# The search's next candidate by an exclusive-or with a second tensor, and the mask's scaling and causal corner on GpSimd

## The chip, the cores and the metric

The kernel runs on one core of a Trainium2 chip. The metric is the device time of one execution in microseconds (us); the figure used is the median of three runs. The engines are named as in the profile: PE (TensorE), DVE (VectorE), ACT (ScalarE), POOL (GpSimd) and SP (SyncE, which only issues DMAs here).

## What is computed

One layer of a streaming encoder, over a prompt of 2048 tokens and a sample of 32 new tokens with 512 cached ones. The change lies in the attention over the prompt. Each token has eight heads of group A (dense, chunk-causal attention) and eight heads of group B. Group B attends only to the 256 keys that an indexer scores highest for the query:

```python
rel = jax.nn.relu(jnp.einsum('bqhd,bsd->bqhs', iqb, ik).astype(jnp.float32))
score = jnp.einsum('bqh,bqhs->bqs', iwb.astype(jnp.float32) * w_scale, rel)
adm = (qp[:, None] // CHUNK) >= k_chunk[None, :]
score = jnp.where(adm[None], score, -jnp.inf)
top_val, top_idx = lax.top_k(score, topk)
...
s = jnp.where(valid[:, :, None, None, :], s, -jnp.inf)
p = jax.nn.softmax(s, axis=-1).astype(v.dtype)
```

Before this stand a normalisation and one large projection, behind it an output projection and a SwiGLU feed-forward block. All results are float32.

## The kernel before

The program runs in stages with a barrier between them: `project`, `keys_and_sample`, `attend_prompt`, `mix_out`, `ffn`. Only `attend_prompt` is touched. It works on 16 tiles of 128 queries; tile n sees W = 128 (n + 1) keys. A tile has 16 slots, one for each head: h = 0 to 7 of group A, h = 8 to 15 of group B. In every slot PE makes the scores of the next slot (`product`, lines 1667, 1651, 1652), DVE takes them from PSUM with the mask added and the row's extreme noted (`minimum`, line 1917, one instruction for each 1024 keys), ACT takes the exponential (line 1760), PE transposes the result (line 1680) and multiplies with the values (line 1700).

Group B keeps no gathered keys: it runs dense with a mask, `chosen` (bf16), which is 0 for the 256 chosen keys and -1e30 elsewhere. Finding them is the `search` of a tile, all on DVE. It bisects the bit pattern of the 256th highest score: for each of the bits 30 to 0 it compares all W scores with the candidate `cand` and counts the hits (`bit`, line 1948, with an accumulator), writes `miss`, which is the bit's value when too few scores pass and 0 otherwise (line 1949), and lets `advance` (line 1943) form the next candidate: cand xor miss xor the next bit. `cand` and `miss` are one uint32 number for each of the 128 queries. In line 1943 `miss` is a scalar operand read through a pointer. Only the last bit uses an exclusive-or of two tensors (line 1945). Two of the 31 bits are counted on ACT (`ask`, `told`, lines 1953, 1767, 1959); they go through `advance` too. Thus each searched tile has 30 runs of line 1943, one of line 1945 and 29 of lines 1948 and 1949. Tiles 2 to 15 are searched, 14 in all. Every DVE instruction of the search is followed by a wait for its own end (`step`).

When the 31 bits are done, `choose` makes the mask in five parts: `above` (line 1998), `equal` (2002), `count` (2005, a scan), `first` (2008) and `mask` (2012: sum of the two hit patterns; 2013: 1/0 turned into 0/-1e30; 2015: the causal corner, the last 128 columns).

The search of tile n + 1 runs beside the heads of tile n: from slot 2 of tile n to slot 1 of tile n + 1 (16 slots; 20 for the last tile, which ends in its own slot 5). A planner in `search` spreads bits and parts over the slots by cost: 1.06 W + 650 for a bit, 1.15 W, 1.0 W, 2.16 W, 1.15 W, 1.0 W for the five parts. DVE works in program order: in each slot the `minimum` of the next slot, then the planned items.

POOL builds the index scores of tile n + 2 in slots 2 to 14 of tile n: for each of eight index heads and each 512 keys a product (line 1857) and a sum (line 1863), each of two SBUF tensors. It also makes the low halves of two query tiles (lines 1841, 1845) and normalises the output (line 1869). After its work for slot 3 it runs line 1845 (`low_sparse`). POOL has no index work in tiles 14 and 15.

Of the kernel before, what the change touches and what calls it, by code (L numbers as in the profile page):

```python
# [24 lines left out]
ALU = mybir.AluOpType  # L25
# [4 lines left out]
P = 128  # L30
# [3 lines left out]
HA, NOPE, ROPE, VA = 8, 64, 32, 64  # L34
# [20 lines left out]
TP = SEQ // P  # L55
# [6 lines left out]
NEG = -1e30  # L62
# [1453 lines left out]
def attend_prompt(nc, io, scr, kv):  # L1516
# [6 lines left out]
    tiles = [PromptTile(n) for n in range(TP)]  # L1523
    slots = [(n, h) for n in range(TP) for h in range(H)]
    TAIL = 1024
# [3 lines left out]
    with ExitStack() as ctx:  # L1529
        m = Mem(nc, ctx, "at")  # L1530
# [4 lines left out]
        tail = m.sb("tail", [P, TAIL], BF16)  # L1535
        score = [m.sb(f"score{a}", [P, SEQ]) for a in range(2)]
        chosen = m.sb("chosen", [P, SEQ], BF16)
# [17 lines left out]
        cand, miss = su[:, 0:1], su[:, 1:2]  # L1555
# [5 lines left out]
        def tally(name, per):  # L1561
            return Tally(m.sem(name), [per(t) for t in tiles])
# [8 lines left out]
                                         for x in ("index_filled", "relu_done", "rel_weighted", "rel_added"))  # L1571
        t_qbhi, t_qblo = (tally(x, lambda t: 1) for x in ("qb_hi_done", "qb_lo_done"))
        t_iw, t_qihi, t_qilo, t_free = (tally(x, lambda t: int(t.searched)) for x in ("iw_scaled", "qi_hi_done", "qi_lo_done", "score_free"))
        s_vec = m.sem("vector_steps")
        block = ctx.enter_context(nc.Block())

# [4 lines left out]
        def index_tile(n):  # L1581

            t = tiles[n + 2] if n + 2 < TP else None
            return t if t and t.searched else None

        def index_units(s, part):

            n, h = slots[s]
            t = index_tile(n)
            if t is None:  # L1590
                return []
            return share(list(range(HI * t.U)), 3 * (h - INDEX_FROM) + part, 3 * INDEX_SLOTS)
# [239 lines left out]
        @block.gpsimd  # L1832
        def _(pool):
            def weights(n):
                pool.wait_ge(in_iw, 16 * (n - 1))
                t_acc.wait(pool, n, 0)
                pool.tensor_scalar(iws[:, :], iw[:, :], (HI * DI) ** -0.5, None, ALU.mult).then_inc(t_iw.sem, 1)

            def low_index(n):
                t_qihi.wait(pool, n, 1)  # L1840
                pool.tensor_tensor(qi_lo[:, :, :], qi_lo[:, :, :].bitcast(F32), qi_hi[:, :, :].bitcast(F32), ALU.subtract).then_inc(t_qilo.sem, 1)

            def low_sparse(n):
                t_qbhi.wait(pool, n, 1)
                pool.tensor_tensor(qb_lo[:, :, :], qb_lo[:, :, :].bitcast(F32), qb_hi[:, :, :].bitcast(F32), ALU.subtract).then_inc(t_qblo.sem, 1)

            def add(n, q):

                t = tiles[n]
                h, u = q // t.U, q % t.U  # L1850
                a, w = t.units[u]
                if q == 0:
                    t_free.wait(pool, n - 2, int(tiles[n - 2].searched))
                t_relu.wait(pool, n, q + 1)
                r = rel[t_relu.at(n, q) % 2][:, 0:w]
                t_iw.wait(pool, n, 1)
                pool.tensor_tensor(r, r, iws[:, h:h + 1].broadcast_to([P, w]), ALU.mult).then_inc(t_wtd.sem, 1)  # L1857
                t_wtd.wait(pool, n, q + 1)
                if h:
                    t_acc.wait(pool, n, q - t.U + 1)  # L1860
                to = score[n % 2][:, a:a + w]
                base = to if h else tail[:, TAIL - w:TAIL] if u == t.U - 1 else tail[:, 0:w]
                pool.tensor_tensor(to, r, base, ALU.add).then_inc(t_acc.sem, 1)  # L1863

            def normed(n, g):
                t_oev.wait(pool, n, g + 1)
                t_inv.wait(pool, n, g + 1)
                o = out[:, :].rearrange("p (h d) -> p h d", h=HA)
                pool.tensor_tensor(o, o, rinv.unsqueeze(2).broadcast_to([P, HA, VA]), ALU.mult).then_inc(t_norm.sem, 1)

            pool.memset(tail[:, 0:TAIL - P], 0.0).then_inc(s_zero, 1)
            pool.wait_ge(s_const, 64)
            pool.tensor_copy(tail[:, TAIL - P:TAIL], prob[1][:, 0:P]).then_inc(s_zero, 1)
            pool.wait_ge(s_zero, 2)
            for s, (n, h) in enumerate(slots):
                if h == 0 and index_tile(n):
                    weights(n + 2)
                    low_index(n + 2)
                for part in range(3):
                    for q in index_units(s, part):  # L1880
                        add(n + 2, q)
                if h == 3:
                    low_sparse(n)
                if s > HA and h % HA == 2:
                    normed((s - 3) // H, (s - 3) % H // HA)
            normed(TP - 1, 1)

        @block.vector
        def _(dve):
            done = [0]  # L1890

            def step(ins):

                ins.then_inc(s_vec, 1)
                done[0] += 1
                dve.wait_ge(s_vec, done[0])

            def minimum(n, h, c):

                t = tiles[n]  # L1900
                s = n * H + h
                if s >= 2 and c == 0:
                    n2, h2 = slots[s - 2]
                    t_turn.wait(dve, n2, (h2 + 1) * tiles[n2].U)
                scale = -QK ** -0.5 if h < HA else -DH ** -0.5
                a, w = t.chunks[c]
                q = h * t.C + c
                t_fill.wait(dve, n, q + 1)
                if h >= HA and t.searched:
                    mask = chosen[:, a:a + w]  # L1910
                elif c == t.C - 1:
                    mask = tail[:, TAIL - w:TAIL]
                else:
                    mask = tail[:, 0:1].broadcast_to([P, w])
                if c:
                    t_max.wait(dve, n, q)
                dve.tensor_tensor_reduce(prob[h % 2][:, a:a + w], p_s[t_fill.at(n, q) % 2][:, 0:w], mask, scale,  # L1917
                                         half[:, h % 2:h % 2 + 1] if c else 3e38, ALU.add, ALU.min,
                                         negm[:, h:h + 1] if c == t.C - 1 else half[:, h % 2:h % 2 + 1]).then_inc(t_max.sem, 1)

            def search(t):
# [6 lines left out]
                s_, h_ = score[t.n % 2][:, 0:t.W], hit[:, 0:t.W]  # L1928
# [11 lines left out]

                def advance(b):
                    if b:
                        step(dve.tensor_scalar(cand, cand, miss, 1 << (b - 1), ALU.bitwise_xor, ALU.bitwise_xor))
                    else:
                        step(dve.tensor_tensor(cand, cand, miss, ALU.bitwise_xor))

                def bit(b):
                    step(dve.tensor_scalar(h_, s_, cand.bitcast(F32), 0.0, ALU.is_ge, ALU.add, cnt))  # L1948
                    step(dve.tensor_scalar(miss, cnt, TOPK - 0.5, float(1 << b), ALU.is_lt, ALU.mult))
                    advance(b)  # L1950
# [14 lines left out]
                for p in range(t.span):  # L1965
# [3 lines left out]
                    if p in HELPED:  # L1969
                        b = bits.pop(0)  # L1970
                        mine.append(lambda b=b, k=HELPED.index(p): told(b, k))
                        spent += 800
                    while bits or rest:
# [4 lines left out]
                        if bits:  # L1978
                            b = bits.pop(0)
# [8 lines left out]
            def choose(t):  # L1988

                thr = cand.bitcast(F32)
                h_, s_, c_ = hit[:, 0:t.W], score[t.n % 2][:, 0:t.W], chosen[:, 0:t.W]

                def above():
                    step(dve.tensor_scalar(c_, s_, thr, 0.0, ALU.is_gt, ALU.add, cnt))
                    step(dve.tensor_scalar(need, cnt, -1.0, float(TOPK), ALU.mult, ALU.add))

                def equal():
                    step(dve.tensor_scalar(h_, s_, thr, None, ALU.is_equal))

                def count():
                    step(dve.tensor_tensor_scan(s_, h_, h_, 0.0, ALU.add, ALU.max))

                def first():
                    step(dve.scalar_tensor_tensor(h_, s_, need, h_, ALU.is_le, ALU.mult))
                    dve.sem_inc(t_free.sem, 1)

                def mask():
                    step(dve.tensor_tensor(c_, c_, h_, ALU.add))
                    step(dve.tensor_scalar(c_, c_, -1.0, -NEG, ALU.add, ALU.mult))
                    a = t.W - P
                    step(dve.tensor_tensor(chosen[:, a:t.W], chosen[:, a:t.W], tail[:, TAIL - P:TAIL], ALU.min))

                return [(1.15 * t.W, above), (1.0 * t.W, equal), (2.16 * t.W, count), (1.15 * t.W, first), (1.0 * t.W, mask)]

            def inverse(n, g):
                t_exp.wait(dve, n, (g + 1) * HA * tiles[n].C)  # L2020
# [8 lines left out]
            dve.wait_ge(s_const, 64)  # L2029
            dve.wait_ge(s_zero, 2)  # L2030
            minimum(0, 0, 0)
            for s, (n, h) in enumerate(slots):
                nxt = after(s)
# [94 lines left out]
```

## Time and profile before

| what | value |
|---|---|
| median of three runs | 4021.95 us (4019.14 to 4025.28) |
| span of the profiled execution | 4030.5 us, its only time on the page |
| attention over the prompt within it | about 720 to 2206 us |
| DVE busy in the whole span | 2164.7 us, 54% |
| POOL busy in the whole span | 1382.2 us, 34% |

The shares over the whole span say little, since the stages have different limits. The profile can be cut into 40 equal slices of 100.8 us; the attention stage covers slices 8 to 22 (partly). Stretches of time below are in us from the start of the span.

### The profile page before, as it was taken

Reading aid. Unit: us, or ns where it says so; the run is one execution under the profiler, and the core shown is the slowest. Engines: PE = TensorE matmul, PEld = TensorE weight load, DVE = VectorE, ACT = ScalarE, POOL = GpSimd, SP = SyncE. Lnnn points to the kernel's source line nnn. Section 1 sums busy time; section 2 is a strip of 40 time slices with the busy share of each in tenths; the row PEclk is TensorE's granted clock in tenths of the full one; section 3 lists DMA queues with packets and bytes.
Section 4 is the critical chain, followed back from the end, with each engine's and each line's share of the span. In section 5 each row is a group of like instructions: output and inputs, shape, how many; then the busy total and the mean of one; then the engine's idle time right before and its main releaser. Section 6 shows DMA issues by size and latency. Waiting matters only on the chain. (4 is left out here: it accounts for less than half of the span.)

```text
span 4030.5 us, 57699 instructions
## 1 busy us (share of the span) xinstructions
PE 3675.7 (91%) x20367; PEld 2824.8 (70%) x20367; DVE 2164.7 (54%) x4098; ACT 1674.0 (42%) x3126; POOL 1382.2 (34%) x894
## 2 busy tenths in 40 slices
PE   7999978787888888899888898999999999999998
PEld 6777744555565555666566776888788788889986
DVE  4222237499998889999994433441344044224411
ACT  4333322455666666676655222331332133223311
POOL 0000010455565555665300001444444444443332
PEclk9999989689999999999999999999999999999999
DMA  4232231201000000000000654334434243433321
GB/s 166 80 90 88 77 94 46 53 28 34 27 21 21 21 21 17 18 10 18 11 16 23 229 205 149 94 100 145 119 94 144 96 122 95 156 110 94 83 105 59
DMA packets 325589, 320.24 MB, mean 79 GB/s; under 512 B 44576, under 2 KB 261424, under 8 KB 325344
## 3 DMA queue, kind: packets, MB, share of 16 engines
q1 hardware_dynamic: 310576, 265.30, 22.3%
q0 software_dynamic: 7488, 25.87, 1.8%
q10 hardware_dynamic: 7344, 26.74, 1.6%
q8 instruction: 103, 1.69, 0.2%
q14 instruction: 78, 0.64, 0.1%
HBM read 247.66 MB, written 70.19 MB: 79 GB/s over the span
## 5 line engine op out<-in xcount | busy, mean ns | idle before, releaser
L1948 DVE TENSOR_SCALAR_CACHE_REDUCE at_hit<-at_score,at_su 128x384 bf16<-128x384 f32 (+13 forms) x406 | 599.6, 1477 | 5.1
L1394 DVE TENSOR_TENSOR ff_a_lo<-ff_prod,ff_a_hi 128x512 f32 (+1 forms) x110 | 410.7, 3734 | 170.8 <-ACT ff_a_hi L1346 170.8
L1249 POOL TENSOR_TENSOR fh_w_lo<-fh_stage,fh_w_hi 128x2048 fp32r<-128x2048 f32 x67 | 309.2, 4615 | 463.6 <-ACT fh_w_hi L1332 463.6
L1680 PE MATMUL at_p_t<-at_ident,at_prob 128*128 128x128 f32 x2176 | 334.6, 290 | 145.5 <-ACT at_prob L1760 144.7
L1249 POOL TENSOR_TENSOR ff_w_lo<-fh_stage,ff_w_hi 128x2048 fp32r<-128x2048 f32 (+1 forms) x68 | 296.2, 4356 | 431.8 <-ACT ff_w_hi L1332 412.8
L1760 ACT ACTIVATE at_prob<-at_prob,at_st 128x1024 f32<-128x1024 f32 (+7 forms) x384 | 342.9, 896 | 170.1 <-DVE at_st L1917 169.8
L1680 PEld LDWEIGHTS at_p_t<-at_ident,at_prob 128*128 128x128 f32 x2176 | 250.7, 145 | 226.1 <-ACT at_prob L1760 195.1
L1857 POOL TENSOR_TENSOR at_rel<-at_rel,at_iws 128x512 f32<-128x512 f32 (+3 forms) x304 | 284.0, 934 | 340.3 <-ACT at_rel L1782 262.9
L1775 ACT ACTIVATE at_probt<-at_p_t 128x512 f32<-128x512 f32 (+3 forms) x640 | 313.9, 533 | 165.9 <-PE at_p_t L1680 162.5
L1342 ACT ACTIVATE ff_prod<-ff_bank 128x512 f32<-128x512 f32 (+1 forms) x110 | 57.0, 518 | 646.2 <-PE ff_bank L97 646.1
L95 PE MATMUL ff_bank<-fh_h_hi,fh_w_hi 128*128 128x512 f32 (+1 forms) x880 | 309.8, 352 | 10.5 <-DVEq L1381 6.9
L1863 POOL TENSOR_TENSOR at_score<-at_rel,at_score 128x512 f32<-128x512 f32 (+3 forms) x266 | 303.4, 1141 | 20.8
L96 PE MATMUL ff_bank<-fh_h_lo,fh_w_hi 128*128 128x512 f32 (+1 forms) x880 | 310.4, 353 | 0.0
L96 PE MATMUL ff_bank<-fh_h_lo,ff_w_hi 128*128 128x512 f32 (+1 forms) x880 | 309.8, 352 | 0.0
L97 PE MATMUL ff_bank<-fh_h_hi,fh_w_lo 128*128 128x512 f32 (+1 forms) x880 | 309.7, 352 | 0.0
L97 PE MATMUL ff_bank<-fh_h_hi,ff_w_lo 128*128 128x512 f32 (+1 forms) x880 | 309.1, 351 | 0.0
L1667 PE MATMUL at_p_s<-kv_KA,at_qa 96*128 96x512 f32 (+3 forms) x640 | 297.0, 583 | 13.2 <-DMA at_prob<-in_causal_bias 9.0
L95 PE MATMUL ff_bank<-fh_h_hi,ff_w_hi 128*128 128x512 f32 (+1 forms) x880 | 308.6, 351 | 0.0
L1408 DVE TENSOR_TENSOR ff_x<-ff_bank,ff_x 128x512 f32<-128x512 f32 (+1 forms) x34 | 23.2, 691 | 472.1 <-PE ff_bank L97 472.0
L1392 DVE TENSOR_TENSOR ff_prod<-ff_bank,ff_prod 128x512 f32<-128x512 f32 (+1 forms) x110 | 64.8, 589 | 355.1 <-ACT ff_prod L1342 355.1
L95 PE MATMUL pj_zp<-pj_w_hi,pj_xt_hi 128*128 128x512 f32 (+1 forms) x544 | 218.4, 402 | 27.0 <-DVE pj_w_lo L474 16.3
L1332 ACT ACTIVATE fh_w_hi<-fh_stage 128x2048 fp32r<-128x2048 f32 x67 | 128.0, 1910 | 231.6 <-PE ff_bank L97 231.6
(313 smaller groups left out, 8052.2 us busy)
## 6 DMA issues: line engine op xcount, KB each, us to landing
fh_stage<-in_w_gate SPq DMA_DIRECT2D x86, 512.0 KB, 3.9
fh_stage<-in_w_up SPq DMA_DIRECT2D x86, 512.0 KB, 5.1
fh_stage<-in_w_down SPq DMA_DIRECT2D x40, 1024.0 KB, 5.1
pj_xt<-in_xT SPq DMA_DIRECT2D x17, 512.0 KB, 3.4
pj_x<-in_x SPq DMA_DIRECT2D x17, 512.0 KB, 4.2
mx_o<-scr_o SPq DMA_DIRECT2D x17, 512.0 KB, 7.1
mx_x<-in_x SPq DMA_DIRECT2D x17, 512.0 KB, 3.6
scr_x<-mx_x ACTq DMA_DIRECT2D x17, 512.0 KB, 8.0
```

The costliest lines, as they stand in the source:

```text
L95: pe.matmul(out, lhs[0], rhs[0], start=start, stop=False)
L96: pe.matmul(out, lhs[0], rhs[1], start=False, stop=False)
L97: return pe.matmul(out, lhs[1], rhs[0], start=False, stop=stop)
L1249: pool.tensor_tensor(w_lo[a][:, 0:w], stage[a][:, 0:w], w_hi[a][:, 0:w].bitcast(F32), ALU.subtract).then_inc(s_wlo, 1)
L1394: dve.tensor_tensor(a_lo[:, ds(2 * q + a, 1), to], prod[b][:, 0:gr.Nh].unsqueeze(1), a_hi[:, ds(2 * q + a, 1), to].bitcast(F32), ALU.subtr ...
L1667: mm = pe.matmul(to, qa[:, h, :], kv["KA"][:, h, a:a + w], start=True, stop=True)
L1680: mm = pe.transpose(p_t[t_turn.at(n, f) % 2][:, b * P:(b + 1) * P], prob[h % 2][:, a + b * P:a + (b + 1) * P], ident[:, :])
L1760: act.activation(to, to, ACT.Exp, bias=negm[:, h:h + 1], scale=-1.0, accum_out=rsum2[:, c, h:h + 1]).then_inc(t_exp.sem, 1)
L1775: act.activation(probt[a][:, 0:w, :], p_t[a][:, 0:w * P], ACT.Copy).then_inc(t_pt.sem, 1)
L1857: pool.tensor_tensor(r, r, iws[:, h:h + 1].broadcast_to([P, w]), ALU.mult).then_inc(t_wtd.sem, 1)
L1863: pool.tensor_tensor(to, r, base, ALU.add).then_inc(t_acc.sem, 1)
L1948: step(dve.tensor_scalar(h_, s_, cand.bitcast(F32), 0.0, ALU.is_ge, ALU.add, cnt))
```

## The change

There are two edits. First, `advance` forms the next candidate by one `scalar_tensor_tensor` instruction, in which the next bit is an immediate number and `miss` is a second tensor; before, it was a `tensor_scalar` with `miss` as pointer scalar. Second, DVE ends the choice with the sum of the two patterns (`join`), and POOL does the scaling and the causal corner in slot 3 of the tile (slot 6 for the last one), after a new wait for DVE. The corner is an addition instead of a minimum. DVE waits for POOL's mask before the first group B scores of the tile. The planner's price of the last part falls from 1.0 W to 0.7 W.

```diff
+        t_choice, t_mask = (tally(x, lambda t: int(t.searched)) for x in ("choice_made", "mask_made"))
+        s_mask = m.sem("mask_steps")
...
+            def mask(n):
+                t = tiles[n]
+                t_choice.wait(pool, n, 1)
+                pool.tensor_scalar(chosen[:, 0:t.W], chosen[:, 0:t.W], -1.0, -NEG, ALU.add, ALU.mult).then_inc(s_mask, 1)
+                pool.wait_ge(s_mask, t_mask.at(n, 1))
+                a = t.W - P
+                pool.tensor_tensor(chosen[:, a:t.W], chosen[:, a:t.W], tail[:, TAIL - P:TAIL], ALU.add).then_inc(t_mask.sem, 1)
...
                 if h == 3:
                     low_sparse(n)
+                if tiles[n].searched and h == (3 if n < TP - 1 else 6):
+                    mask(n)
...
                 if h >= HA and t.searched:
+                    if h == HA and c == 0:
+                        t_mask.wait(dve, n, 1)
                     mask = chosen[:, a:a + w]
...
                 def advance(b):
                     if b:
-                        step(dve.tensor_scalar(cand, cand, miss, 1 << (b - 1), ALU.bitwise_xor, ALU.bitwise_xor))
+                        step(dve.scalar_tensor_tensor(cand, cand, 1 << (b - 1), miss, ALU.bitwise_xor, ALU.bitwise_xor))
...
-                def mask():
-                    step(dve.tensor_tensor(c_, c_, h_, ALU.add))
-                    step(dve.tensor_scalar(c_, c_, -1.0, -NEG, ALU.add, ALU.mult))
-                    a = t.W - P
-                    step(dve.tensor_tensor(chosen[:, a:t.W], chosen[:, a:t.W], tail[:, TAIL - P:TAIL], ALU.min))
-
-                return [(1.15 * t.W, above), (1.0 * t.W, equal), (2.16 * t.W, count), (1.15 * t.W, first), (1.0 * t.W, mask)]
+                def join():
+                    dve.tensor_tensor(c_, c_, h_, ALU.add).then_inc(t_choice.sem, 1)
+                    t_choice.wait(dve, t.n, 1)
+
+                return [(1.15 * t.W, above), (1.0 * t.W, equal), (2.16 * t.W, count), (1.15 * t.W, first), (0.7 * t.W, join)]
```

On DVE, at the end of the search of tile 13 (W = 1792), the order before was this; `at_su` holds `cand` and `miss`, `at_hit` and `at_chosen` the two patterns, and the rows that read `at_p_s` are `minimum`:

```order
L1998 TENSOR_SCALAR at_chosen,at_st<-at_score,at_su 128x1792
L1999 TENSOR_SCALAR at_st<-at_st 128x1
L1917 ISA at_prob,at_st<-at_p_s,at_tail,at_st 128x768
L1917 ISA at_st 128x1
L2002 TENSOR_SCALAR at_hit<-at_score,at_su 128x1792
L2005 SCALAR_TENSOR_TENSOR at_score<-at_hit 128x1792
L1917 ISA at_prob,at_st<-at_p_s,at_tail 128x1024
L1917 ISA at_st 128x1
L2008 SCALAR_TENSOR_TENSOR at_hit<-at_score,at_st,at_hit 128x1792
L1917 ISA at_prob,at_st<-at_p_s,at_tail,at_st 128x768
L1917 ISA at_st 128x1
L2012 TENSOR_TENSOR at_chosen<-at_chosen,at_hit 128x1792
```

At the same place in the changed program stand these rows. Its line numbers are higher by 14 in this part:

```order
L2016 TENSOR_SCALAR at_hit<-at_score,at_su 128x1792
L1931 ISA at_prob,at_st<-at_p_s,at_tail 128x1024
L1931 ISA at_st 128x1
L2019 SCALAR_TENSOR_TENSOR at_score<-at_hit 128x1792
L1931 ISA at_prob,at_st<-at_p_s,at_tail,at_st 128x768
L1931 ISA at_st 128x1
L2022 SCALAR_TENSOR_TENSOR at_hit<-at_score,at_st,at_hit 128x1792
L2026 TENSOR_TENSOR at_chosen<-at_chosen,at_hit 128x1792
L2037 TENSOR_TENSOR at_st<-at_st 128x8
```

The two instructions behind line 2012 (2013 and 2015) are gone from DVE, and in this tile the scan has moved behind the next `minimum`, one slot later. In other tiles the new price moves one or two bits by a slot.

On POOL, slot 3 of tile 13 reads as follows in the changed program; `at_qb_lo` is the low half of the group B queries, and the rows of `at_rel` and `at_score` are the index work of tile 15:

```order
L1859 TENSOR_TENSOR at_rel<-at_rel,at_iws 128x512
L1865 TENSOR_TENSOR at_score<-at_rel,at_tail 128x512
L1847 TENSOR_TENSOR at_qb_lo<-at_qb_lo,at_qb_hi 128x1024
L1870 TENSOR_SCALAR at_chosen<-at_chosen 128x1792
L1873 TENSOR_TENSOR at_chosen<-at_chosen,at_tail 128x128
L1859 TENSOR_TENSOR at_rel<-at_rel,at_iws 128x512
L1865 TENSOR_TENSOR at_score<-at_rel,at_score 128x512
```

The two rows that write `at_chosen` are new there; before, line 1845 (now 1847) was followed by the next index product at once.

## Rows read from the trace of the kernel before

**Rows 1.** Page, busy tenths of the span in 40 slices.

```profile
DVE  4222237499998889999994433441344044224411
...
POOL 0000010455565555665300001444444444443332
```

**Rows 2.** Stretches: us, then PE, PEld, DVE, ACT, POOL busy, clock, DMA.

```profile
757.00:1953.00 1196.00, 1023.51 (x6966) 707.67 (x6966) 1089.60 (x2447) 760.74 (x1712) 700.23 (x659) 0.93 0.08 23
...
989.00:1064.00 75.00, 58.59 (x409) 41.32 (x407) 70.40 (x174) 45.06 (x102) 43.24 (x36) 0.93 0.09 24
1692.00:1821.00 129.00, 117.44 (x850) 83.17 (x849) 118.72 (x208) 85.39 (x184) 76.24 (x69) 0.96 0.06 16
1953.00:2085.00 132.00, 115.64 (x874) 83.60 (x873) 116.00 (x187) 76.39 (x152) 4.44 (x3) 0.92 0.04 12
2085.00:2206.00 121.00, 115.98 (x985) 83.46 (x982) 74.26 (x111) 77.48 (x154) 5.13 (x4) 1.00 0.02 6
```

**Rows 3.** Waits of DVE from 804 to 2085 us: total, times, longest.

```profile
DVE at_prob L1917 <- PE at_p_s L1667: 29.7, 22, 4.0
DVE at_prob L1917 <- PE at_p_s L1652: 12.2, 3, 5.3
DVE at_su L1959 <- ACT at_signs L1767: 10.3, 17, 2.8
```

**Rows 4.** DVE groups by line, 720 to 2206 us: busy, mean ns, idle before.

```profile
L1948 DVE TENSOR_SCALAR_CACHE_REDUCE at_hit<-at_score,at_su 128x384 bf16<-128x384 f32 (+13 forms) x406 | 599.6, 1477 | 5.1
...
L1943 DVE TENSOR_SCALAR at_su<-at_su 128x1 uint32<-128x1 uint32 x420 | 90.0, 214 | 14.9
L1949 DVE TENSOR_SCALAR at_su<-at_st 128x1 uint32<-128x1 f32 x406 | 62.4, 154 | 14.1
...
L2013 DVE TENSOR_SCALAR at_chosen<-at_chosen 128x384 bf16<-128x384 bf16 (+13 forms) x14 | 9.8, 697 | 0.5
...
L2015 DVE TENSOR_TENSOR at_chosen<-at_chosen,at_tail 128x128 bf16<-128x128 bf16 x14 | 6.4, 456 | 0.5
...
L1945 DVE TENSOR_TENSOR at_su<-at_su 128x1 uint32<-128x1 uint32 x14 | 5.7, 408 | 0.5
```

**Rows 5.** Instructions of lines 1943 and 1945: ns least/median/most, first and last start.

```profile
L1943 DVE TENSOR_SCALAR at_su<-at_su x420: 212/214/217, 771.6 to 2113.5; 128x1 uint32<-128x1 uint32 x140
...
L1945 DVE TENSOR_TENSOR at_su<-at_su x14: 159/159/2111, 809.5 to 2120.2; 128x1 uint32<-128x1 uint32 x14
```

**Rows 6.** DVE in order of time: start us, us.

```profile
1154.08 0.15 DVE L1949 TENSOR_SCALAR at_su<-at_st 128x1 uint32<-128x1 f32 x1
1154.27 2.11 DVE L1945 TENSOR_TENSOR at_su<-at_su 128x1 uint32<-128x1 uint32 x1
1156.42 1.28 DVE L1998 TENSOR_SCALAR_CACHE_REDUCE at_chosen<-at_score,at_su 128x1024 bf16<-128x1024 f32 x1
```

**Rows 7.** POOL in order of time, same stretch.

```profile
1154.00 2.37 POOL L1841 TENSOR_TENSOR at_qi_lo<-at_qi_lo,at_qi_hi 128x1024 fp32r<-128x1024 f32 x1 [5.41 <-ACT at_qi_hi L1786]
```

**Rows 8.** POOL groups by line, 720 to 2206 us.

```profile
L1863 POOL TENSOR_TENSOR at_score<-at_rel,at_score 128x512 f32<-128x512 f32 (+3 forms) x266 | 303.4, 1141 | 20.8
L1857 POOL TENSOR_TENSOR at_rel<-at_rel,at_iws 128x512 f32<-128x512 f32 (+3 forms) x304 | 284.0, 934 | 340.3 <-ACT at_rel L1782 262.9 <-issue 50.8 <-DVEq L2009 25.9
L1863 POOL TENSOR_TENSOR at_score<-at_rel,at_tail 128x512 f32<-128x512 f32 (+3 forms) x38 | 39.5, 1039 | 3.0
L1845 POOL TENSOR_TENSOR at_qb_lo<-at_qb_lo,at_qb_hi 128x1024 fp32r<-128x1024 f32 x16 | 37.8, 2361 | 9.2 <-ACT at_qb_hi L1790 9.2
L1841 POOL TENSOR_TENSOR at_qi_lo<-at_qi_lo,at_qi_hi 128x1024 fp32r<-128x1024 f32 x14 | 33.9, 2420 | 116.9 <-ACT at_qi_hi L1786 116.9
L1869 POOL TENSOR_TENSOR at_out<-at_out,at_st 128x512 f32<-128x512 f32 x32 | 33.4, 1042 | 238.8 <-DVE at_st L2026 199.6 <-ACT at_out L1802 39.2
L1837 POOL TENSOR_SCALAR at_iws<-at_iw 128x8 f32<-128x8 f32 x14 | 3.3, 232 | 29.1 <-DMA at_iw<-scr_iw 29.1
```

**Rows 9.** DVE in order of time, end of the last tile's search.

```profile
2138.53 1.22 DVE L2012 TENSOR_TENSOR at_chosen<-at_chosen,at_hit 128x2048 bf16<-128x2048 bf16 x1
2139.78 0.69 DVE L2013 TENSOR_SCALAR at_chosen<-at_chosen 128x2048 bf16<-128x2048 bf16 x1
2140.51 0.23 DVE L2015 TENSOR_TENSOR at_chosen<-at_chosen,at_tail 128x128 bf16<-128x128 bf16 x1
...
2145.95 1.23 DVE L1917 CUSTOM_DVE_ANT_0 at_prob<-at_p_s,at_chosen 128x1024 f32<-128x1024 f32 x1 [1.79 <-PE at_p_s L1652]
```

## Prediction

> **What bounds the kernel now.** I read four views, in this order. The slices of the span show DVE at 8 or 9 tenths from the 11th to the 22nd, where POOL stands at about half [rows 1]. The stretches, each cut at the first `minimum` of a tile, show who is full: DVE is busy for 70.4 of 75 us in tile 5 and for 118.7 of 129 us in tile 12, and PE for 58.6 and 117.4 [rows 2]. What is left of DVE's time is mostly the few tens of ns between an instruction and the next one that waits for it. The waits confirm this: from 804 to 2085 us, 1281 us, DVE waited 29.7 + 12.2 us for scores from PE and 10.3 us for ACT's signs, 52 us in all [rows 3]. So from tile 2 to tile 14 DVE's own instructions set the pace, and a ns more or less on DVE there is nearly a ns of the kernel. Only the last tile differs: there DVE is busy for 74.3 of 121 us and PE for 116.0 [rows 2]. Stages before and after are not touched and begin at a barrier, so what attention gains or loses goes through to the end.
>
> **The change part by part.**
>
> *The pointer scalar.* Line 1943 runs 420 times at 214 ns; line 1949, which has no pointer, takes 154 ns [rows 4]. The new form has an immediate and two tensors. The nearest row is line 1945, the exclusive-or of the same two uint32 columns, at 159 ns in its median [rows 5]. I take 159: 420 x (214 - 159) = 23 us less, if nothing holds it up.
>
> *What holds it up.* The same row has a mean of 408 ns and a longest of 2111 [rows 4, 5]. The longest one started at 1154.27 and took 2.11 us, so it ended at 1156.38; POOL had begun a 2.37 us product of two SBUF tensors at 1154.00, which ended at 1156.37 [rows 6, 7]. The column had been written by DVE itself (line 1949, done at 1154.23), so no data was missing. The DVE instruction simply did not get going until POOL was almost through: 0.16 us before 1156.38 is 1156.22, or 0.15 us ahead of POOL's recorded end. Line 1943 stands beside the same POOL work 420 times, and no run of it took over 217 ns [rows 5], so the one-tensor form is not held. The price of the edit is therefore the chance to start inside a POOL instruction, times what is left of it, 420 times instead of 14.
>
> The Trainium skill, SBUF — State Buffer, section "Who interferes with whom", says the same: a DVE instruction with two SBUF inputs contends with a GpSimd instruction that reads SBUF, and one of the two fully blocks, while a DVE instruction with at most one SBUF input outside the two-port modes does not. By that rule the edit is a loss and not a gain; the trace agrees, with the 2.11 us beside 159 ns [rows 5 to 7].
>
> *The size of it.* A POOL instruction of length d holds DVE for h = d - 0.15 us, and an exclusive-or that starts at a random moment waits h x h / 2 for each such instruction, over the stretch. The groups give [rows 8]: line 1857, 304 x 0.784 x 0.784 / 2 = 93; line 1863, 266 x 0.991 x 0.991 / 2 = 131 and 38 x 0.889 x 0.889 / 2 = 15; line 1841, 14 x 2.27 x 2.27 / 2 = 36; line 1845, of which 14 lie there, 14 x 2.21 x 2.21 / 2 = 34; line 1869, 28 x 0.892 x 0.892 / 2 = 11. The sum is 320 us x us. The searches of tiles 2 to 14 run from about 757 to 1953 us, 1196 us, so the mean wait is 0.27 us, for 13 x 30 = 390 instructions: 104 us. The 30 of tile 15 fall into a stretch where POOL is busy for 4.4 of 132 us [rows 2] and pay nothing. When the stretch grows by some 5% the POOL work is thinner by as much, and 99 us remain. Line 1945 gives an independent size: (408 - 214) x 420 = 81 us net, where my terms make 99 - 23 = 76.
>
> The bounds: below, no wait at all, 0 us. Above, DVE falls into step with POOL, whose product and sum follow each other at once, so that each exclusive-or which meets POOL at work waits for a whole one of about 0.9 us. POOL is busy for 700.2 of the 1196 us [rows 2], 0.585: 0.585 x 390 x 0.9 = 205 us. I take 99, the row's mean, near to what line 1945 shows.
>
> *Scaling and corner leave DVE.* Lines 2013 and 2015 go: 9.8 + 6.4 us, and 1 us for the gaps before them, 17 us [rows 4]. The sum of the patterns stays, with a wait for its own end as before.
>
> *They arrive at POOL.* 14 times a scaling of W bf16 numbers and a sum of 128. POOL's only one-tensor row is 232 ns for 8 columns, and its two-tensor row costs 1042 ns for 512 [rows 8], so the scaling costs between 0.23 us and 2.03 ns a column, for the middling W of 1152 2.3 us. I take 1.2 us, with 0.4 us for the corner; this is in the middle, as no row is near. On POOL it hides: between the end of slot 1, when the choice is made, and slot 7, when DVE reads the mask, lie five slots; tile 5 takes 75 us for 16 slots [rows 2], 4.7 a slot, so 23 us there, and smaller tiles have smaller masks. In the last tile the sum of the patterns ends at 2139.75 and the first read of `chosen` starts at 2145.95 [rows 9], 6.2 us for at most 4.2 + 0.4 us of POOL work, on an idle POOL. Behind the new wait on POOL stand the index products of slot 4; the choice is made two slots earlier, so the wait is passed without stopping. But the scaling reads SBUF, and so holds the exclusive-ors of the next search as well. One of those comes each 1196 / 390 = 3.1 us; 1.05 x 1.05 / 2 / 3.1 = 0.18 us, 13 times, is 2 us; at the upper price 2.15 x 2.15 / 2 / 3.1 x 13 = 10 us. Less than nothing is excluded. I take 3.
>
> *The planner's price.* It moves a bit or a scan by one slot. Where every slot is bound by DVE, the place costs nothing; a few slots wait for PE. I take 0, with 5 us to either side.
>
> *What the waits give back.* Part of the 52 us that DVE now waits [rows 3] can be filled by the delay. PE's scores depend on DVE's earlier ones, so most waits shift along. I take 15 us back; bounds 0 and 52.
>
> *Sum.* -23 + 99 - 17 + 3 - 15 = +47 us. Against the profiled execution, whose span is 4030.5, this makes 4078; the median of the runs lies 8.6 below that span, so 4021.95 + 47 = 4069, said as 4070.
>
> **Rivals.**
>
> *No hold-up on one column.* The instruction takes 159 ns wherever it stands, and line 1945's long cases have another cause. Then -23 - 17 = -40 us: 3982 us, faster. For it speaks the median of 159; against it the row at 1154.27, which ends with POOL's [rows 6, 7]. It decides if the mean of the new line stays below 214 ns.
>
> *The delay is filled.* The hold-ups are there, but so is slack: POOL's work comes in bursts after ACT, the DVE waits of 52 us go, and the net is the hold-up at half its size: -23 + 52 - 17 = +12, less some of the waits, about 0: 4022 us. For it speaks PE's 117.4 of 129 us in tile 12 [rows 2], that is, DVE is not alone near the end; against it that DVE is full in the small tiles too.
>
> *In step.* The upper bound: +205 - 23 - 17 = +165, 4187 us. For it speaks that one bit of the search takes on average 1.48 + 0.15 + 0.21 us and some gaps [rows 4], about 1.9 us, and a pair of product and sum 0.93 + 1.14 = 2.07 us [rows 8]: close enough to stay in step for a while. Against it: ACT releases the products in groups, and W changes from tile to tile. Half of this lock, about 4120, is likelier than all of it.
>
> *The mask comes late.* If POOL lags by four slots, DVE would stand before the first group B scores of each tile. POOL waited 262.9 us for ACT's products [rows 8], so it is ahead of its work, and I give this no chance of its own.
>
> **How the numbers follow.** My forecast of about 4070 (4040 to 4105) 0.66; in step, wholly or by half, 0.18; filled 0.08; no hold-up 0.08. The range is 4018 to 4135: it takes in the filled case and part of the locked one, and leaves out the faster one. A difference of less than 0.2%, 8 us, cannot be told from none. Faster 0.09, the same 0.05, slower 0.86.
>
> **What would show it.** In the profile after, the new exclusive-or should have a median near 160 to 300 ns, a mean of about 0.16 + 0.24 = 0.40 us and a longest over 2 us, and in tile 15 exactly 159; the count line stays at its old mean. The stage should grow from tile 2 to tile 14 and not in tile 15. POOL's scaling should stand in slot 3 with no DVE wait for it. I am wrong if the new line's mean is below 214 ns, if it is near 0.7 us, or if DVE waits for POOL ahead of group B.

## The result and the profile after

The changed kernel takes 4083.41 us (4081.58 to 4084.15, four runs) where the kernel before, run beside it, takes 4022.6. The ratio is 1.0148, with a 95% interval of 1.0134 to 1.0163: slower by 60.8 us, against 47 forecast. A second measurement of the same two kernels gave 1.0145 (1.013 to 1.016).

In the profiled executions the span goes from 4030.5 to 4082.3 us, 51.8 more; 46.6 of it is the attention stage, which takes 1474.1 us before and 1520.7 after, and most of the rest lies ahead of the stage, where nothing was changed. The stretches of the changed kernel, cut at the first `minimum` of tiles 5, 12, 14 and 15, with the columns of [rows 2], are these:

```profile
1004.90:1084.90 80.00, 60.92 (x402) 45.03 (x403) 75.44 (x173) 46.28 (x104) 44.80 (x39) 0.89 0.09 26
1734.40:1867.40 133.00, 116.22 (x847) 82.50 (x847) 123.86 (x207) 85.31 (x183) 78.33 (x71) 0.97 0.06 16
2007.20:2136.00 128.80, 115.19 (x883) 82.51 (x882) 113.20 (x183) 76.52 (x152) 6.66 (x5) 0.94 0.04 12
2136.00:2257.00 121.00, 115.12 (x977) 82.63 (x975) 75.21 (x109) 77.13 (x153) 7.11 (x6) 1.00 0.02 6
```

Tile 5 grows from 75 to 80 us and its DVE time from 70.4 to 75.4; tile 12 from 129 to 133, DVE from 118.7 to 123.9 [rows 2]. What the tiles gain in length, DVE gains in busy time. Tile 14, beside which POOL has no index work, is a little shorter than before. So the loss is where the exclusive-ors meet POOL's index work. The groups of DVE in the attention stage of the changed kernel show which line has it (columns as in [rows 4]):

```profile
L1957 DVE SCALAR_TENSOR_TENSOR at_su<-at_su 128x1 uint32<-128x1 uint32 x420 | 158.9, 378 | 14.5
...
L1959 DVE TENSOR_TENSOR at_su<-at_su 128x1 uint32<-128x1 uint32 x14 | 8.2, 587 | 0.5
```

Line 1957 is the new form of line 1943: 158.9 us against 90.0 [rows 4]. Line by line (least, median, most ns):

```profile
L1957 DVE SCALAR_TENSOR_TENSOR at_su<-at_su x420: 158/160/2284, 773.7 to 2167.1; 128x1 uint32<-128x1 uint32 x140
```

The median of 160 ns is what the edit was good for, 54 ns less than 214. 420 x 160 ns are 67.2 us; the other 91.7 us are hold-ups. One run of the line and the POOL instruction at work then, DVE first and POOL second, in order of time:

```profile
1298.16 0.15 DVE L1963 TENSOR_SCALAR at_su<-at_st 128x1 uint32<-128x1 f32 x1
1298.35 2.28 DVE L1957 SCALAR_TENSOR_TENSOR at_su<-at_su 128x1 uint32<-128x1 uint32 x1
```

```profile
1298.26 2.37 POOL L1847 TENSOR_TENSOR at_qb_lo<-at_qb_lo,at_qb_hi 128x1024 fp32r<-128x1024 f32 x1
```

One column of 128 numbers took 2.28 us, from 1298.35 to 1300.63. POOL's 2.37 us instruction had begun 0.09 us earlier and ended at 1300.63 too. I put each run of line 1957 that took over 200 ns beside the POOL instruction that ended with it, to within 0.02 us. There are 172; 84 ended with POOL's sum (line 1865) and lost 43.4 us, 70 with the product (1859), 28.6 us, 11 with the low half of the group B queries (1847), 16.4 us, 5 with the output's normalisation, 2.7 us, and 2 with the new mask instructions, 0.6 us. That is the whole of the 91.7. In the kernel before, 198 runs of the pointer form, line 1943, began with 0.2 us or more of a POOL instruction still to go, and none took over 217 ns [rows 5].

The mask's move did what it says. The new lines on POOL (columns as in [rows 8]):

```profile
L1870 POOL TENSOR_SCALAR at_chosen<-at_chosen 128x384 bf16<-128x384 bf16 (+13 forms) x14 | 16.9, 1206 | 23.2 <-DVE at_chosen L2026 22.1
L1873 POOL TENSOR_TENSOR at_chosen<-at_chosen,at_tail 128x128 bf16<-128x128 bf16 x14 | 6.0, 427 | 1.2
```

POOL waited for DVE's choice once, for 22.1 us, in the last tile, where it has nothing else to do. DVE's waits in tiles 2 to 14 of the changed kernel (columns as in [rows 3]) name no POOL:

```profile
DVE at_prob L1931 <- PE at_p_s L1669: 29.1, 18, 4.2
DVE at_su L1973 <- ACT at_signs L1769: 11.2, 18, 2.8
DVE at_prob L1931 <- PE at_p_s L1654: 9.4, 4, 4.3
```

### The profile page after: what moved, and what is told of

It reads as the page before. It is cut to its first block and busy times, and to the rows that moved or that the text cites. A ratio compares the mean times of both kernels' runs of the same rounds, so it can differ in the third digit from the quotient of the medians.

```text
span 4082.3 us, 57712 instructions
## 1 busy us (share of the span) xinstructions
PE 3693.0 (90%) x20367; PEld 2837.6 (70%) x20367; DVE 2216.9 (54%) x4070; ACT 1675.2 (41%) x3126; POOL 1405.8 (34%) x922
## 5 line engine op out<-in xcount | busy, mean ns | idle before, releaser
L95 PE MATMUL ff_bank<-fh_h_hi,fh_w_hi 128*128 128x512 f32 (+1 forms) x880 | 309.8, 352 | 10.5 <-DVEq L1381 6.9
```

The costliest lines, as they stand in the source:

```text
L95: pe.matmul(out, lhs[0], rhs[0], start=start, stop=False)
```

## The experiments

Twelve runs were made; two of them repeat earlier kernels. "Before" is always the kernel before on the same chips.

**The exclusive-or alone**, on the kernel before (the second time is further down):

```diff
-    step(dve.tensor_scalar(cand, cand, miss, 1 << (b - 1), ALU.bitwise_xor, ALU.bitwise_xor))
+    step(dve.scalar_tensor_tensor(cand, cand, 1 << (b - 1), miss, ALU.bitwise_xor, ALU.bitwise_xor))
```

> The exclusive-or edit alone, everything else as before. Theory A (a DVE instruction with two SBUF tensors waits until POOL's running instruction is through): the changed kernel is 60.8 us over the kernel before, and the mask's move should have saved 13 to 17 of it, so this one should be slower still, by 70 to 80 us, 4093 to 4103 us; the new line has a median of 159 to 160 ns and a mean near 380. Rival B (most of the loss comes from the mask's move, by waits or by POOL falling behind): between 4022 and 4060 us. Rival C (the new form is just a slower instruction): its median is over 214 ns.

Measured: 4089.73 us, ratio 1.0160 (1.0147 to 1.0174), 64 us slower. Rivals B and C are out; theory A had 70 to 80 and was a little high. The line, and the two lines that this kernel still has on DVE:

```profile
L1943 DVE SCALAR_TENSOR_TENSOR at_su<-at_su 128x1 uint32<-128x1 uint32 x420 | 163.7, 390 | 14.5
...
L2013 DVE TENSOR_SCALAR at_chosen<-at_chosen 128x384 bf16<-128x384 bf16 (+13 forms) x14 | 7.4, 530 | 0.5
L2015 DVE TENSOR_TENSOR at_chosen<-at_chosen,at_tail 128x128 bf16<-128x128 bf16 x14 | 4.0, 285 | 0.5
```

**The mask alone**: the changed kernel with line 1957 turned back into the pointer form.

> The mask's scaling and corner on POOL, with the planner's new price, and the exclusive-or as before. Theory A: lines 2013 and 2015 leave DVE, 17 us, and POOL's two new instructions meet no DVE instruction that they could hold, apart from the few of the choice itself: 4003 to 4010 us, 12 to 20 us less. Rival B: the move costs, 4022 us or more, and DVE shows waits for POOL ahead of group B.

Measured: 4007.95 us, ratio 0.9956 (0.9944 to 0.9969), 17.9 us faster, as theory A had it. So the change holds a gain and a loss, and the loss is the larger.

**The planner's price alone**, on the kernel before:

```diff
-    return [..., (1.0 * t.W, mask)]
+    return [..., (0.7 * t.W, mask)]
```

> The kernel before with the planner's price of the last part at 0.7 W instead of 1.0 W; no instruction differs, only the slot in which some bits and scans stand. Theory A, in which DVE is full in every slot: within 5 us of 4022. Rival D (the place of the scan matters, since it meets POOL's long instruction of slot 0 in another way or leaves a slot that waits for PE): over 8 us to either side.

Measured: 4024.14 us, ratio 0.9997 (0.9988 to 1.0006). The place of a bit or a scan makes no difference clear of noise, which is some 5 us here.

**The mask alone, and the last bit in the pointer form too**:

```diff
-    step(dve.tensor_tensor(cand, cand, miss, ALU.bitwise_xor))
+    step(dve.tensor_scalar(cand, cand, miss, 0, ALU.bitwise_xor, ALU.bitwise_xor))
```

> The mask's move as in the run before, and the last bit's exclusive-or of two tensors turned into the pointer form (with an immediate 0 beside it). Theory A: of the 5.7 us of line 1945, 14 x 0.214 = 3.0 us remain, so 2.7 us less than the mask's move alone: about 4001 to 4008 us. It would be the fastest of all so far. Rival: if a pointer scalar could be held as well, no gain.

Measured: 4005.26 us, ratio 0.9952 (0.9939 to 0.9965). The two medians on the same chip differ by 2.7 us, the number expected, though their intervals overlap. The line itself is clear; 1959 is the last bit's:

```profile
L1957 DVE TENSOR_SCALAR at_su<-at_su 128x1 uint32<-128x1 uint32 x420 | 90.0, 214 | 14.9
...
L1959 DVE TENSOR_SCALAR at_su<-at_su 128x1 uint32<-128x1 uint32 x14 | 3.0, 214 | 0.5
```

No run of the last bit is held any more.

**POOL's instructions cut in two**, in the changed kernel; the sum is cut in the same way:

```diff
-    pool.tensor_tensor(r, r, iws[:, h:h + 1].broadcast_to([P, w]), ALU.mult).then_inc(t_wtd.sem, 1)
+    if w == 512:
+        pool.tensor_tensor(r[:, 0:256], r[:, 0:256], iws[:, h:h + 1].broadcast_to([P, 256]), ALU.mult)
+        pool.tensor_tensor(r[:, 256:512], r[:, 256:512], iws[:, h:h + 1].broadcast_to([P, 256]), ALU.mult).then_inc(t_wtd.sem, 1)
+    else:
+        ...
```

> The changed kernel with each of POOL's index products and sums over 512 columns cut into two instructions of 256 columns. POOL's work is the same or somewhat more: by rows of before a piece of 256 takes 0.61 and 0.70 us, so a pair takes 2.6 instead of 2.3 us. Theory A (DVE waits to the end of the running instruction, whatever its length): the waits of the exclusive-or from these instructions fall to about half, from some 92 us in all to some 60, and the kernel is 25 to 35 us faster than the changed one, about 4050 to 4060. Rival E (DVE and POOL share the path by turns, so that what counts is POOL's busy time): the waits stay at 92 us or rise to 100, and the time at 4083 or more.

Measured: 4047.81 us, ratio 1.0066 (1.0049 to 1.0083), 36 us under the changed kernel. POOL's busy time in the stage rose from 750 to 812 us, and the hold-ups fell all the same:

```profile
L1965 DVE SCALAR_TENSOR_TENSOR at_su<-at_su 128x1 uint32<-128x1 uint32 x420 | 135.5, 323 | 14.5
```

135.5 - 67.2 = 68 us of hold-ups against 92. This decides between "DVE waits to the end of the running instruction" and "the two share by turns": more POOL time in shorter pieces costs DVE less. Rival E is out. Theory A's sizes were missed by a little: it had some 60 us of hold-ups, and 25 to 35 us of gain.

**The same cut in the kernel before.**

> The same cut of POOL's instructions in the kernel before, as a control of what the cut itself costs. POOL works 10% longer and has room; Theory A: 4018 to 4030 us, no difference that matters.

Measured: 4015.57 us, ratio 0.9978 (0.9969 to 0.9988), some 7 to 9 us faster. The expectation was a miss: the kernel before also had hold-ups that the cut shortens. DVE's busy time in the stage falls from 1284.4 to 1276.9 us; line 2013, 9.8 us before, has 7.6 here, and line 2015 goes from 6.4 to 4.5 [rows 4]:

```profile
L2021 DVE TENSOR_SCALAR at_chosen<-at_chosen 128x384 bf16<-128x384 bf16 (+13 forms) x14 | 7.6, 541 | 0.5
L2023 DVE TENSOR_TENSOR at_chosen<-at_chosen,at_tail 128x128 bf16<-128x128 bf16 x14 | 4.5, 320 | 0.5
```

If the cut is worth as much elsewhere in the changed kernel, about 28 of its 36 us there are the exclusive-or's; its hold-ups fell by 23.

**POOL's index instructions made short**, in the changed kernel and, as control, in the kernel before. The index work is left out except for the first 8 columns of each piece; the scores are 0 elsewhere, and the choice of keys is therefore another one.

```diff
+    for k in range(2):
+        pool.memset(score[k][:, :], 0.0)
...
+    w = 8
     r = rel[t_relu.at(n, q) % 2][:, 0:w]
```

> The changed kernel with POOL's index products and sums over the first 8 columns of each piece only (and the scores set to 0 once at the start), so the search runs on scores that are mostly 0; its number of instructions does not depend on the data. POOL's instructions shrink from about 1 us to about 0.2. Theory A: the exclusive-or's waits nearly vanish (under 20 us in all, from POOL's other lines), and against the control, the kernel before with the same cut, this one is faster by some 20 to 35 us: the edit turns from a loss into a gain. Rival F (the loss is in where the new instructions stand or in the mask's move, not in POOL's work): it stays 40 to 60 us slower than the control.

> The control: the kernel before with POOL's index products and sums over the first 8 columns of each piece only. Theory A: DVE set the pace before and has only some 20 us of hold-ups in the choice's lines (2002, 2005, 2008, 2012, 2013, 2015, 1945), so 4000 to 4020 us.

Measured: the changed kernel 3996.09 us (0.9938, 0.9922 to 0.9955), the control 4008.06 (0.9962, 0.9948 to 0.9976). The sign has turned: 12 us faster than the control instead of 61 slower than before, so rival F is out. The size was missed, 12 for 20 to 35; the control came as expected. The rows of the changed kernel with short POOL instructions, its exclusive-or, POOL's shortened product and the POOL line that holds most:

```profile
L1960 DVE SCALAR_TENSOR_TENSOR at_su<-at_su 128x1 uint32<-128x1 uint32 x420 | 88.8, 211 | 14.5
```

```profile
L1860 POOL TENSOR_TENSOR at_rel<-at_rel,at_iws 128x8 f32<-128x8 f32 x304 | 62.3, 205 | 763.7 <-ACT at_rel L1784 686.8 <-issue 54.8 <-DVEq L2026 22.0
...
L1847 POOL TENSOR_TENSOR at_qb_lo<-at_qb_lo,at_qb_hi 128x1024 fp32r<-128x1024 f32 x16 | 37.7, 2354 | 10.8 <-ACT at_qb_hi L1792 10.8
```

304 products and as many sums are still there, of 0.2 us each, and they hold four exclusive-ors, for 0.2 us together. 14 others end with line 1847 and lose 20.9 us: one 2.35 us instruction in each tile, right where the next search has its bits, costs about as much as the pointer form did. The other four meet the output's normalisation and lose 0.7 us. That is why this kernel's line is at 88.8 and the control's at 90.0 us. The 12 us are then mostly the mask's, as far as the lines tell: its two lines take 6.7 and 3.2 us of DVE in the control, and nothing here.

**POOL's product replaced by a memset**, in the changed kernel. The product of score and weight is left out; every key gets the same score.

```diff
-    pool.tensor_tensor(r, r, iws[:, h:h + 1].broadcast_to([P, w]), ALU.mult).then_inc(t_wtd.sem, 1)
+    pool.memset(r, 0.125).then_inc(t_wtd.sem, 1)
```

> The changed kernel with POOL's 304 index products (line 1859, 1 us each) replaced by memsets of the same tile to a constant, which write SBUF and read nothing; the scores are then the same number for every key, so the choice is another one, with the same instructions. Theory A1 (only a POOL instruction that reads SBUF holds DVE, as the Trainium skill, SBUF — State Buffer, section Who interferes with whom, has it): the 70 hold-ups of 28.6 us in all that ended with the product vanish, those with the sum stay: the exclusive-or line falls from 159 to about 130 us. Theory A2 (any POOL instruction holds): the memsets hold as the products did, for their own length, and the line stays near 159 us unless the memset is much shorter.

Measured: 4038.36 us, ratio 1.0039 (1.0024 to 1.0054). The line stands at 122.4 us where theory A1 had about 130: the 28.6 us with the product are gone, and those with the sum fell from 43.4 to 37.4 us as well. POOL's memsets take 143.4 us in all:

```profile
L1957 DVE SCALAR_TENSOR_TENSOR at_su<-at_su 128x1 uint32<-128x1 uint32 x420 | 122.4, 291 | 14.5
```

```profile
L1859 POOL MEMSET at_rel<- 128x512 f32 (+3 forms) x304 | 143.4, 472 | 458.7 <-ACT at_rel L1784 380.4 <-issue 58.0 <-DVEq L2023 19.9
```

37 exclusive-ors began inside a memset with at least 0.12 us of it to go, and the longest of them took 161 ns. No hold-up ended with one. With at least 0.2 us to go, 18 began inside a memset and none was held; in the same execution 100 began so inside a POOL instruction that reads SBUF, and all 100 were held. An example of the first kind, DVE and then POOL:

```profile
1682.29 0.16 DVE L1957 SCALAR_TENSOR_TENSOR at_su<-at_su 128x1 uint32<-128x1 uint32 x1
```

```profile
1682.17 0.53 POOL L1859 MEMSET at_rel<- 128x512 f32 x1 [0.77 <-ACT at_rel L1784]
```

So it is not POOL being busy that holds DVE, but POOL reading SBUF. The rule in the Trainium skill, SBUF — State Buffer, section "Who interferes with whom", says this of instructions that only write; the trace agrees, 37 cases of 37.

**The changed kernel and the exclusive-or alone, once more, on one chip.**

> The changed kernel once more, beside the next run, to see whether the two edits add up. The exclusive-or alone was measured at 1.0160 and the mask alone at 0.9956 of the kernel before; the product is 1.0115, or 4069 us. Theory A (they add, and the earlier 1.0148 was noise between chips): 1.0115 to 1.013. Rival G (the mask's move is worth less once DVE is held up by POOL): 1.0145 or more, 4081 us.

> The exclusive-or edit alone once more, on the same chip as the changed kernel. Both theories: 1.016, 4087 to 4092 us. Theory A has the changed kernel 15 to 18 us below this one, Rival G 4 to 9 us.

Measured: 4084.28 us (1.0145, 1.013 to 1.016) and 4088.64 us (1.0164, 1.015 to 1.0178). The mask's move is worth 4.4 us here (6.3 us between the first two measurements), and 17.9 us alone. The edits do not add; of the two expectations rival G's came true. DVE's busy time in the attention stage, in the row for the exclusive-or alone and then in that for the changed kernel of this pair:

```profile
724.10:2258.90 1534.80, 1292.61 (x8841) 900.63 (x8840) 1355.24 (x2774) 928.41 (x2073) 726.91 (x683) 0.91 0.07 20
```

```profile
722.70:2247.00 1524.30, 1294.03 (x8841) 903.81 (x8840) 1339.08 (x2746) 929.73 (x2073) 750.12 (x711) 0.91 0.07 20
```

DVE works 16.2 us less, the stage is 10.5 us shorter, and DVE's idle time is 5.7 us longer. The profiled execution of the exclusive-or alone was 7.7 us above the median of its runs, so the stage of a middling one gains less than 10.5. With the mask alone, against the kernel before, the same sum comes out the other way; the kernel before first:

```profile
720.20:2194.30 1474.10, 1277.83 (x8841) 890.01 (x8840) 1284.42 (x2774) 928.20 (x2073) 727.71 (x683) 0.92 0.08 21
```

```profile
720.50:2170.70 1450.20, 1254.56 (x8842) 875.19 (x8841) 1265.67 (x2746) 927.56 (x2073) 750.12 (x711) 0.94 0.08 21
```

DVE works 18.8 us less and is idle for 5.2 us less, and the granted clock of the stage goes from 0.92 to 0.94, where it stays at 0.91 in the pair above. So the difference lies less in DVE's work than in what surrounds it: PE is busy for 23 us less with the mask alone, and for 1.4 us more in the pair. Which of these is cause and which is effect was not settled.

**The fastest version**: the mask on POOL, all exclusive-ors in the pointer form, POOL's index instructions cut in two.

> The mask on POOL, all exclusive-ors in the pointer form, and POOL's index instructions over 512 columns cut in two. The cut alone saved 7 us in the kernel before, where the two-tensor lines of the choice (2002 to 2015) were held for less. Theory A: some 3 to 6 us below the 4005 of the mask's move with the pointer form, about 4000 us. Rival: the cut's gain lay in lines 2013 and 2015, which are gone here: no difference, 4005.

Measured: 3998.47 us, ratio 0.9937 (0.9925 to 0.995), 25 us faster than before and 85 us faster than the changed kernel. It is the fastest kernel that leaves no work out; its interval overlaps that of the version without the cut (0.9939 to 0.9965), so what the cut adds is likely and not shown.

## Why the prediction was right, point by point

*What bounds the kernel.* Right: line 1957 has 158.9 - 90.0 = 69 us more than line 1943, lines 2013 and 2015 took 16 us off DVE, DVE is busy for 50.9 us more in the stage, and the stage is 46.6 us longer. The tile without POOL work did not grow.

*The pointer scalar.* 23 us less forecast at 159 ns; the median is 160.

*The hold-ups.* 99 us forecast from POOL's own durations, 91.7 measured; "a mean of about 0.40 us" was 0.378. The upper bound, DVE in step with POOL, did not come: 172 of 420 were held, for 0.53 us each. For product and sum the assumption of a random moment came out well: about 29 and 45 us by the formula, 28.6 and 43.4 measured. For POOL's two 2.4 us instructions it failed. Line 1845, now 1847, has 34 / 1196 x 390 = 11 us in the formula and took 16.4. Line 1841, now 1843, has 36 / 1196 x 390 = 12 us and took none: it held the last bit's line 1959 three times, for 6.0 us, but not one run of line 1957. Both run once a tile at a set place, one where the next search has bits and one where the choice stands. The two errors cancel in part, and that is luck.

The second size, 81 us from line 1945, was near by luck too. Its mean of 408 ns comes from 12 runs at 159 ns and two held ones. Both of these, the longer of them shown in [rows 6, 7], ended with line 1841, the POOL line that no run of line 1957 met. Two cases are no measure of 420. The forecast "in tile 15 exactly 159" had one exception: the last run of line 1957, at 2167.1, met line 1847 and took 2.07 us.

*Scaling and corner.* 17 us forecast, 17.9 measured with the edit alone; beside the exclusive-or it was worth 4 to 6, which the sum did not foresee. On POOL I took 1.2 and 0.4 us; they are 1.206 and 0.427. Their hold was forecast at 3 us and is 0.6.

*The wait for the mask.* Hidden, as argued. In the last tile the corner is done at 2193.67, as the first row shows, 3.6 us before DVE reads `chosen` at 2197.28. The profile names no releaser for that read ("issue"); before, the same read waited 1.79 us for PE's scores [rows 9], and it waits as long here:

```profile
2193.24 0.43 POOL L1873 TENSOR_TENSOR at_chosen<-at_chosen,at_tail 128x128 bf16<-128x128 bf16 x1
```

```profile
2197.28 1.23 DVE L1931 CUSTOM_DVE_ANT_0 at_prob<-at_p_s,at_chosen 128x1024 f32<-128x1024 f32 x1 [1.78 <-issue]
```

*The planner's price.* 0 forecast; a ratio of 0.9997 measured, no difference clear of noise.

*What the waits give back.* This term was wrong. I took 15 of 52 us; the waits of tiles 2 to 14 went from 52.2 [rows 3] to 49.7, so 2.5 us came back. That the waits for PE shift along with DVE's delay, as the prediction also had it, fits, but no run separates it. Without this term the sum would have been +62, beside the 60.8 measured. Part of that closeness is luck, as the profiled pair differs by 51.8 only: the profiled execution of the kernel before was 8 us above the median of its runs, which lie between 4016.6 and 4032.2 over all the measurements here. DVE's 51 us more of work are the part of the 60.8 that the traces show; the other 10 stay open.

## What to carry to other kernels

An instruction's undisturbed duration is not its price: look at its longest case, and at what another engine was doing then. In this search an operand that turned from a pointer scalar into a second SBUF tensor bought 54 ns and opened each run of the line to whatever POOL was reading; a tiny instruction in a serial chain suffers most, since it pays up to a whole POOL instruction for one column. Where both must be, keep POOL's instructions short, or give DVE a form that the trace shows beside POOL's work without a long case, as line 1943's is: 212 to 217 ns over 420 runs.

## What the runs showed of the hardware that was not expected

In the kernel with short POOL instructions, one 2.35 us instruction per tile cost 1.5 us each time it was met, 20.9 us over 14 meetings, while 608 instructions of 0.2 us cost 0.2 us together. And POOL's memset over 512 columns, 0.53 us, held nothing, beside a product over the same tile at 1.04 us that did.

One SBUF tensor alone does not make a DVE instruction safe. Line 2013 of the kernel before reads one tensor and no pointer, and it was held too. DVE first, POOL second:

```profile
1080.55 1.11 DVE L2013 TENSOR_SCALAR at_chosen<-at_chosen 128x896 bf16<-128x896 bf16 x1
```

```profile
1080.14 1.28 POOL L1857 TENSOR_TENSOR at_rel<-at_rel,at_iws 128x512 f32<-128x512 f32 x1 [5.13 <-DVEq L2009]
```

It took 1.11 us for 896 columns here, and 0.69 us for 2048 columns beside an idle POOL [rows 9]. Four of its 14 runs were held in this way, and the cut of POOL's instructions in two brought the line from 9.8 to 7.6 us. The prediction's "the one-tensor form is not held" is right for line 1943, which it was said of, and not for every line with one tensor. What sets the two apart was not tested.
